# Channel-major turning of the first norm's tiles: by transposing transfers in place of TensorE transposes and PSUM copies

### Which function is being tuned?

```python
for i in range(DEPTH):                                  # DEPTH = 1
    h = rmsnorm(x, attn_norm[i])                        # over 1024 channels
    proj = jnp.einsum('bsd,dc->bsc', h, w_in[i])        # 5792 columns
    dq, dk, dv, cq, ckv, kr, ga, gb = jnp.split(proj, IN_SPLIT_POINTS, axis=-1)
    ...                                                 # rope, differential attention, latent attention
    merged = sigmoid(ga + b_gate[i, 0]) * out_a + sigmoid(gb + b_gate[i, 1]) * out_b
    x = x + jnp.einsum('bsd,de->bse', merged, w_out[i])
    h = rmsnorm(x, ffn_norm[i])
    hid = silu(h @ w_ffn_gate[i]) * (h @ w_ffn_up[i])
    x = x + hid @ w_ffn_down[i]
    h = rmsnorm(x, ple_norm[i])
    x = x + (p[i] @ w_ple[i]) * sigmoid(h @ w_ple_gate[i] + b_ple_gate[i])
return rmsnorm(x, final_norm)
```

### Which lines change?

`hnA` has three buffers instead of two. SyncE waits for each normalised tile and issues a transposing transfer from `hnA` to `hT` on its own queue, between its loads of x; VectorE waits for the transfer of three tiles before when it reuses a buffer. The latent product waits for the transfer. TensorE's transposes of these tiles and both kinds of copies from PSUM are gone.

```diff
-        hnA = [at("hnA%d" % i, R0 + o, [128, D], BF16) for i, o in enumerate((108544, 112640))]
+        hnA = [at("hnA%d" % i, R0 + o, [128, D], BF16) for i, o in enumerate((108544, 110592, 112640))]
...
+        def turned_a(e, s, t):
+            e.wait_ge(d_hA[t % 3], 16 * (s * (6, 5, 5)[t % 3] + t // 3 + 1))
...
                 for i in range(NT + 4):
-                    if i < NT:
-                        T = s * 3 * NT + i
-                        b = 6 + i % 2
-                        use(("nA", s, i), b)
-                        e.wait_ge(n_hn, T + 1)
-                        out = bk(b).bitcast(BF16)
-                        for c in range(8):
-                            ins = e.transpose(out=out[:, c * 128:(c + 1) * 128],
-                                              in_=hnA[i % 2][:, c * 128:(c + 1) * 128], identity=ident[:])
-                        ins.then_inc(full[b], 1)
...
-                        wait_tile(("nA", s, t))
+                        turned_a(e, s, t)
                         ts_ = slice(t * 128, (t + 1) * 128)
...
             def pe_r(s):
-                for t in (NT - 2, NT - 1):
-                    wait_tile(("nA", s, t))
...
-                    if i < NT and i % 2 == 0:
-                        b = filled(("nA", s, i))
-                        e.activation(out=hT[:, :, i * 128:(i + 1) * 128],
-                                     in_=bk(b).bitcast(BF16).rearrange("p (c t) -> p c t", c=8),
-                                     func=AF.Copy).then_inc(back[b], 1)
...
-                if t >= 2:
-                    if st == "G":
-                        turned(e, s, t - 2)
-                    else:
-                        filled(("n" + st, s, t - 2))
+                if t >= 3 and st == "A":
+                    turned_a(e, s, t - 3)
+                elif t >= 2 and st == "G":
+                    turned(e, s, t - 2)
+                elif t >= 2 and st == "E":
+                    filled(("nE", s, t - 2))
...
-                    if i < NT and i % 2:
-                        b = filled(("nA", s, i))
-                        e.tensor_copy(out=hT[:, :, i * 128:(i + 1) * 128],
-                                      in_=bk(b).bitcast(BF16).rearrange("p (c t) -> p c t", c=8)).then_inc(back[b], 1)
...
+            def turn_a(s, t):
+                e.wait_ge(n_hn, s * 3 * NT + t + 1)
+                e.dma_start_transpose(out=hT[:, :, t * 128:(t + 1) * 128], in_=hnA[t % 3][:]).then_inc(d_hA[t % 3], 16)
...
                 for t in range(6, NT):
+                    turn_a(s, t - 6)
                     load_x(s, t)
+                for t in range(NT - 6, NT):
+                    turn_a(s, t)
                 gone(("lt", s, NT - 1))
```

More of the change, by code:

```diff
@@ L255, in build_program @@
         d_hG = [sem("d_hG%d" % i) for i in range(2)]
+        d_hA = [sem("d_hA%d" % i) for i in range(3)]
         vs = sem("vs")
@@ L1061, in normed @@
                 e.wait_ge(n_rstd, T + 1)
-                if t >= 2:
-                    if st == "G":
-                        turned(e, s, t - 2)
-                    else:
-                        filled(("n" + st, s, t - 2))
-                e.scalar_tensor_tensor(out=hns[st][t % 2][:], in0=xsA[t % 6][:] if st == "A" else x1[:, t, :],
+                if t >= 3 and st == "A":
[4 more added lines that the diff above has]
+                    filled(("nE", s, t - 2))
+                e.scalar_tensor_tensor(out=hns[st][t % len(hns[st])][:], in0=xsA[t % 6][:] if st == "A" else x1[:, t, :],
                                        scalar=nstat[:, c + 2:c + 3], in1=gbc[st][:], op0=ALU.mult,
```

### What did one profiled run look like?

The page is one execution under the profiler, slowest core; times in us unless marked ns, Lnnn a source line. Parts: engine busy times, 40 slices in busy tenths (PEclk is TensorE's granted clock), DMA queues, the critical chain, the costliest instruction groups (busy, mean ns, idle before and its releaser), DMA issues.

```text
span 3054.7 us, 57965 instructions; the slowest of 8 cores (3035.7 to 3054.7 us)
## 1 busy us (share of the span) xinstructions
PE 2846.5 (93%) x20688; PEld 1579.0 (52%) x20688; DVE 1316.5 (43%) x2365; ACT 1272.1 (42%) x1737; POOL 573.4 (19%) x946
## 2 busy tenths in 40 slices
PE   4899989889999999999978999898899999999998
PEld 2445445555444448548543554455544444584583
DVE  4755435554336221222776553445543362212237
ACT  3255557887223210220452555688852231102114
POOL 3510011121111110111366000112211021001113
PEclk9999999999999999999999999999999999999999
DMA  8323321120334766576554223301113357847952
GB/s 177 77 70 67 72 27 29 29 41 22 37 42 117 93 92 81 80 97 96 166 146 98 69 57 62 41 22 34 31 34 37 40 126 92 108 62 84 116 85 111
DMA packets 296248, 226.62 MB, mean 74 GB/s; under 512 B 99362, under 2 KB 269346, under 8 KB 295972
## 3 DMA queue, kind: packets, MB, share of 16 engines
q0 software_dynamic: 230240, 113.00, 30.0%
q1 hardware_dynamic: 65732, 109.91, 12.2%
HBM read 290.77 MB, written 33.55 MB: 106 GB/s over the span
## 4 chain that ended last, share of the span: by engine, by line
PE 80%; DVE 7%; issue 4%; ACT 4%; DMA 2%; POOL 2%; DVEq 0%; SPq 0%; ACTq 0%; POOLq 0%
PE ps L475 59%; PE ps L717 7%; PE ps L692 4%; PE ps L642 3%; ACT pt L952 2%; PE ps L664 2%; DMA wslot<-w_ukv_v 2%; PE ps L597 1%; PE ps L540 1%; PE ps L519 1%; ACT pt L950 1%; DVE odf L1235 1%; DVE onm L1237 1%; DVE onm L1221 1%; PE ps L613 1%
## 5 line engine op out<-in xcount | busy, mean ns | idle before, releaser
L475 PE MATMUL ps<-h2T,wslot 128*128 128x512 bf16 x2816 | 610.1, 379 | 0.0
L952 ACT ACTIVATE pt<-ps 128x1024 bf16<-128x1024 f32 (+1 forms) x576 | 528.1, 980 | 114.7 <-PE ps L692 113.8
L475 PEld LDWEIGHTS ps<-h2T,wslot 128*128 128x128 bf16 x2816 | 275.0, 98 | 329.0
L475 PE MATMUL ps<-hT,wslot 128*128 128x512 bf16 x1792 | 415.4, 381 | 3.9 <-DVE QT L1147 3.5
L950 ACT ACTIVATE pt<-ps 128x1024 bf16<-128x1024 f32 (+1 forms) x320 | 276.0, 894 | 228.8 <-PE ps L642 183.5
L994 ACT ACTIVATE sg<-ps 128x512 f32<-128x512 f32 x176 | 105.1, 597 | 634.9 <-PE ps L475 634.9
L717 PE MATMUL ps<-V,pt 128*128 128x129 bf16 x4352 | 329.2, 223 | 6.5 <-POOL pt L1535 5.4
L475 PE MATMUL ps<-wslot,hid 128*128 128x256 bf16 x2816 | 308.1, 273 | 0.0
L717 PEld LDWEIGHTS ps<-V,pt 128*128 128x128 bf16 x4352 | 251.9, 99 | 102.4 <-issue 96.0
L1303 DVE TENSOR_TENSOR hid<-ps,sg 128x512 bf16<-128x512 f32 x176 | 121.6, 691 | 417.1 <-PE ps L475 417.1
L475 PEld LDWEIGHTS ps<-wslot,hid 128*128 128x128 bf16 x2816 | 275.5, 98 | 32.7
(11 more groups left out here) (153 smaller groups left out, 3294.1 us busy)
## 6 DMA issues: line engine op xcount, KB each, us to landing
wslot<-w_ffn_gate POOLq DMA_DIRECT2D x44, 512.0 KB, 6.8
wslot<-w_ffn_up POOLq DMA_DIRECT2D x44, 512.0 KB, 9.1
wslot<-w_ffn_down POOLq DMA_DIRECT2D x16, 1408.0 KB, 12.0
xsA<-x SPq DMA_DIRECT2D x32, 512.0 KB, 10.5
xsD<-x SPq DMA_DIRECT2D x32, 512.0 KB, 3.4
y<-ys SPq DMA_DIRECT2D x32, 512.0 KB, 2.6
scr<-stg SPq DMA_DIRECT2D x24, 512.0 KB, 2.9
rtab<-rope_tabs SPq DMA_DIRECT2D x32, 256.0 KB, 3.4
```

What stands on the lines that cost most here:

```text
L475: ins = e.matmul(out, lhsT=lh, rhs=rh, start=i == 0, stop=i == n - 1)
L952: e.activation(out=p[:].rearrange("p (m q) -> p m q", m=2)[:, :, 0:w], in_=pair(r).rearrange("p (m q) -> p m q", m=2)[:, :, 0:w], func=AF.Exp,
```

### What were the times without the change?

| what | value |
|---|---|
| time, median of 3 runs | 3227.0 us (3053.6, 3283.68, 3227.0) |
| span of the profiled execution, slowest core (core 2) | 3054.7 us (its eight cores 3035.7 to 3054.7 us) |
| PE / DVE / ACT / POOL busy over the span | 2846.5 / 1316.5 / 1272.1 / 573.4 us |
| first stage of sequence 0, 80 to 100 us: PE / DVE / ACT / POOL busy of 20.00 us | 17.23 / 16.72 / 11.81 / 10.06 us |
| DMA share at 20 to 30, 40 to 50, 50 to 60, 60 to 70, 80 to 100 us | 1.04, 0.92, 1.14, 0.60, 0.01 |
| DMA share in sequence 1, at 1550 to 1560, 1560 to 1570, 1590 to 1600 us | 1.08, 1.22, 0.00 |
| first stage's longest waits of PE: for `w_lat` (sequence 0), for `w_ukv_v` (0 and 1) | 14.4, 4.8 and 2.4 us |

### What was predicted before the run?

The prediction took TensorE and VectorE to bound the first stage together through the latents' norm. It summed 3054.7 - 4 + 13 + 3 to about 3067 us and predicted 3066 us, between 3044 and 3094.

### Did it help?

The kernel now needs 1.1% more time.

The changed kernel took 3080.25, 3087.76 and 3091.19 us where the kernel before took 3053.6: ratio 1.0108, 95% interval 1.0065 to 1.0152. That is some 33 us more, 1.1%. The time before is a single run here; nineteen more of the kernel before, taken beside the experiments, lie between 3048.78 and 3056.55 us. The medians of all runs (3089.48 against 3255.34 us) say nothing of the change, since they mix in runs in which the cores of a die had a lower clock; every ratio here leaves such runs out. The execution profiled after has a span of 3078.7 us (core 5); the median of its eight cores is 3071.8 us against 3043.8 us before, 28 us more.

A forecast was written before the change was run, and what follows sets the result against it.

The forecast's parts named there:

- the start of each sequence: First tile of each sequence: first turning starts only after SyncE's constants, near 21 us; about 3 us added at sequence 1's seam.
- The slack of 6.4 us: Mid-stage tile, ready at 86.04 us, latent product near 92.4: a transfer landing in 5.1 us, at most 10.4, just fits.
- The landing time in the crowded stretch: First half of the first stage: turnings wait behind loads of x in the same queue, estimated at 10 to 12 us.
- Crowded tiles at 6 us each: First stage, 6 tiles per sequence: 1.7 us more each, some 20 us, partly hidden behind weight waits: 8 to 18 us.
- the 13 us: Amount added in the forecast sum for the slower tiles in the crowded first half of the stage, estimated at 8 to 18 us.
- The gain: First stage on quiet transfers: removed transposes and copies shorten some 20 tiles by at most 0.4 us each, 0 to 8 us.

### Why was the prediction wrong?

**The direction held, the size did not.** The prediction was 3066 us, 11 us over the profiled execution before; the measured loss was 1.08%, some 33 us. Its mechanism, TensorE waiting for turns that land late (a turn is the transposing transfer of one tile), was right, but most of the loss was at another tile than the one where the prediction put it.

**The main cause.** The latent product of the first tile of each sequence waits for the first turn, which is issued when the 16 DMA engines are full. In sequence 0 that product started at 44.5 us in place of 31.9, and in sequence 1 the gap before it grew by 11.8 us more (medians of eight cores): 24.4 of the 28 us by which the cores' spans grew. With the first three tiles turned by TensorE again the ratio fell from 1.0108 to 1.0029 (1.0016 to 1.0042), with the first six to about 1.000 (3050.86 and 3057.47 us against 3051.9). With the kernel before kept whole and 32 transfers of that size added that nobody read, the ratio was 1.0018: it is the waiting for them that costs, more than their work.

**The step that failed: the start of each sequence.** The prediction gave it 3 us in all: it noted that the first turn starts near 21 us, but added nothing for that, and put 3 us at the seam between the sequences. The two together were 24.4 us. The trace before spoke against both. In sequence 0 TensorE was idle until `w_lat` landed near 32 us, so a turn issued at 21 us had 11 us; it was issued at 23.6 and landed 22.9 us later. At the seam, before, the latent product came 7.5 us after the norm of the first tile began (1541.38 to 1548.84 us, on the slowest core). The changed program has the last store of y ahead of the turn: norm at 1551.87, turn issued at 1556.49, product at 1569.80 (slowest core again), 17.9 us in all. The slack of 6.4 us that the prediction worked out was that of a tile in mid-stage (6.0 us by the row itself, since the next product there starts at 92.04 us).

**The landing time in the crowded stretch.** The prediction took 10 to 12 us, from the 10.5 us of a load of x. That 10.5 us is the median of all 32 such loads. The four that SyncE issued from 18 to 40 us, where the first turn now stands, took far longer in the same trace, on its slowest core:

```profile
L1607 SPq DMA_DIRECT2D xsA<-x x4: 327/1650/3476, 20.9 to 39.1; - x4
DMA to landing us min/median/max: 16.9/29.5/30.8
```

The first turn took 22.9 us there (22.1 to 28.3 us over the cores), in line with these loads. Turns issued later fit the estimate better: 10.8 to 12.9 us with three tiles left on TensorE, and 12.6 to 15.2 us for the first three of sequence 1. The first turn stood behind six loads of x and the constants in its own queue, and beside six weight loads in the other. With those weight loads held back until it had landed it took 13.3 us, and in sequence 1 3.8 to 4.8 us; the ratio fell to 1.0068. The Trainium skill, DMA: Bandwidth & Descriptors, section Queues, rings and completion order, says that a DMA engine alternates between the queues that have work, a packet at a time; the trace agrees in that holding back the other queue's loads shortened this transfer, though it cannot show the alternation itself.

**Crowded tiles at 6 us each.** The prediction's largest term: six tiles of each sequence at 6 us in place of 4.36, 8 to 18 us in all. In the changed kernel it did not show: from the first latent product to the last the stage took 65.6 us in sequence 0 (67.7 before) and 68.5 us in sequence 1 (66.7 before). Since the first product came 12 us later, the crowd had mostly passed when tiles 3 to 8 were due: from 60 us on every turn landed within 4.6 us. So the 13 us that the sum held for this term stood in, by luck, for part of what it had left out at the start. With three tiles on TensorE the first product was early again, and then the term appeared: TensorE waited 4 to 10 us for tile 3, and the last latent product of sequence 0 was 5 us later than in the kernel before. How much of these 5 us is the wait and how much the work that the transfers add is not separated; with the unread transfers, which nobody waits for, that product was late by as much.

**The gain.** Forecast at up to 0.4 us a tile, 0 to 8 us. In the free stretch a tile takes 4.10 us, not 4.36: 0.26 us, less than the 0.45 us of TensorE that went. TensorE's wait for the normed latents grew, as the timeline of core 5 shows, two lines before and then three after (start, length, instruction, idle before):

```profile
81.38 0.49 PE L500 MATMUL ps<-ident_s,ltm 128*128 128x128 bf16 x6 [0.28 <-DVE ltm L1118]
86.17 0.49 PE L500 MATMUL ps<-ident_s,ltm 128*128 128x128 bf16 x6 [0.54 <-DVE ltm L1118]
...
79.55 0.50 PE L495 MATMUL ps<-ident_s,ltm 128*128 128x128 bf16 x6 [1.05 <-DVE ltm L1103]
83.49 0.49 PE L495 MATMUL ps<-ident_s,ltm 128*128 128x128 bf16 x6 [0.73 <-DVE ltm L1103]
87.75 0.49 PE L495 MATMUL ps<-ident_s,ltm 128*128 128x128 bf16 x6 [1.05 <-DVE ltm L1103]
```

The stage is paced by the round from latent product through ScalarE's squares, GpSimd's power and VectorE's norm back to TensorE, and part of the work that left each engine only became idle time in it.

**Was it the order of SyncE's queue?** Not alone. With the first three turns issued ahead of the constants, the first latent product of sequence 0 was on time (31.3 us), but VectorE then waited 25.6 us for the rotary table, and the ratio stayed at 1.0092.

**What stays open.** Whether transfers in the free stretch alone gain anything: the run with six tiles on TensorE had two readings, on either side of the kernel before. In sequence 0, how the 13.3 us of landing time that stayed with the next weights held back divide between SyncE's own constants, x and `w_lat`. And whether an order with the rotary table first and the turns next would have served both.

### What carries over to other kernels?

Before a turn, a copy or any short step on an engine is given to a transfer, ask for the first tile of each stage, not only for a tile in its middle: here the slack was least and the DMA queues were fullest there. Take the landing time from the same stretch of the trace, with what the queue already holds ahead of it, not from a median over the whole program (10.5 us for a load of x here, 29.5 us in the stretch that counted). If the transfer pays at all, leave the first tiles on the engine and use it once the loads have landed.

### What did the runs show of the hardware?

- A transposing transfer of a 128 x 1024 bf16 tile within SBUF moves 256 KB in 1,056 packets under 512 B. With the engines free it lands 3.1 us after its issue begins. By the queue's share over the whole program it takes about 1.7 us of all 16 engines. From 90 to 106 us on core 5, where the queues carried almost nothing but four turns, the share was 33.7%, or 1.35 us each. A plain load of x of 512 KB landed in 3.4 us in the quiet stage where x is read again. The Trainium skill, Advanced Engine Details and Errata, section X-Bar Transpose (TRN2), has transposing transfers as fast as plain ones, at 350 to 400 GB/s. Here 256 KB in 1.35 us is about 194 GB/s, and in 1.7 us about 154 GB/s, by shares that are themselves rough; the measurement decides.
- While the first turn was in flight, from 35 to 40 us, the DMA share was 1.26 and the traffic 102 GB/s; in the kernel before the same five microseconds had 0.94 and 152 GB/s on the same core. Full engines then moved less, but that the turn is the reason is not shown: the five microseconds before those, without any turn, had 0.98 and 120 GB/s in the kernel before.
- In a crowd the turn was no slower than a plain load: on the slowest core before, loads of x issued from 20.9 to 39.1 us took 16.9 to 30.8 us, and the first turn after took 22.1 to 28.3 us on the eight cores.
- The issue of such a transfer is not free of the crowd: 1.22 us when the engines are free, 10.81 and 7.13 us for the first two, and SyncE's next loads wait behind it.
- On core 5 after, the granted clock was 0.50 of full speed (1.2 of 2.4 GHz) from 1555 to 1570 us, after TensorE had fallen idle at the seam, 0.51 from 1570 to 1575 us, and back at 1.00 from 1575 us. The first latent product of sequence 1 ran at 0.63 us for a product of 512 columns, against 0.38 us at the full clock. The kernel before had this too: 0.52 from 1540 to 1550 us on the same core, and 0.63 us for its first products of that sequence.
